# Layer 0 of a gated linear recurrence: queries and gates evicted by Silu, keys made by GpSimd, and the order of the layer as a table

### What is the reference?

```python
def even_mixer(h, s0_a, s0_b, lb, w_in, gk_w, gk_b, gn_w, w_out):
    p = h @ w_in
    aq, ai, af_f, af_b, ag, bq, bk, bv, bg, bl_f, bl_b = jnp.split(p, EVEN_SPLIT_IDX, axis=-1)
    def log_forget(a):      # log(lb + (1 - lb) * sigmoid(a))
        return jnp.logaddexp(jnp.log(lbf), jnp.log1p(-lbf) + jax.nn.log_sigmoid(a.astype(jnp.float32)))
    lf_f = hd(log_forget(af_f), H_A)
    lf_b = hd(log_forget(af_b), H_A)
    o_a, st_a = bidir_scan(hd(jax.nn.silu(aq), H_A), (-jnp.expm1(lf_f), -jnp.expm1(lf_b)),
                           hd(ai, H_A), (lf_f, lf_b), s0_a)
    ...                     # GLA: 4 heads, keys shared by both directions, low-rank gates
    o = jnp.concatenate([o_a, o_b], axis=2)
    o = group_rms_norm(o, gn_w).astype(h.dtype) * jax.nn.silu(jnp.concatenate([ag, bg], axis=-1))
    return o @ w_out, st_a, st_b
```

### Which lines change?

Queries of passes 0 to 3 and all output gates are now evicted by one Silu on ScalarE; before, ScalarE wrote tanh(x/2) and VectorE multiplied (tanh + 1) by the bank, the factor one half being carried by other constants. The tanh of a decay gate is written into the key's buffer, the logarithm reads it from there, and GpSimd turns it into the key in place; before, ScalarE wrote tanh to the gate's buffer and then the affine key from it. The wait for the ends of the last scan moves from the tanh to the logarithm. The order of all four engines in layer 0 is a written table instead of the scheduler's result.

```diff
-    ...            (the scheduler: durations, dependencies, rings, priorities)
+    return {eng: [(w[0],) + tuple(int(c, 16) for c in w[1:]) for w in text.split()] for eng, text in ORDER.items()}
...
+ORDER = { "PE": ..., "ACT": """
+        h00 h02 h06 h04 h20 h22 a00 h24 h26 L000 v05 s7 s5 s4 v04 s6 e1 g000 b00 v00 b02 g020 a02 h10 q00 L020 h12 v01 L001 X000 L021 h14 X001 h16 a10 g100
+        l40 q01 q02 b01 a01 L011 v02 L010 L100 T000 T001 X011 X020 v10 g010 X010 v14 v03 A00 b11 T011 g110 a12 X021 L120 l41 b10 L111 L101 b12 q11 T021 T010
+        a11 g120 L110 L121 X111 T020 A02 v13 l42 X100 q12 O000 q10 O010 b21 R010 v11 X101 T100 X121 O020 T111 A10 L211 X110 A12 R000 v15 b20 T101 g220 a20 b22
...
+    "POOL": """
+        E000 E020 C001 C000 Z10 C010 E010 C011 E011 E001 C020 A00 E021 Z11 W2 B00 C021 K000 V2 K011 C101 E100 C111 A02 K001 C110 K010 C100 E101 E111 E110 C120
...
 unit0 (ScalarE):
-                elif u[0] == "g" or (u[0] == "q" and n < 4):
-                    i = halved.index(u)
-                    if i >= 2:
-                        act.wait_ge(*d_u0.at(halved[i - 2]))
-                    eng.activation(out=tq[i % 2], in_=bank[:, :], func=AF.Tanh, scale=0.5).then_inc(*a_u0.up(u))
+                elif u[0] == "g":
...
+                    eng.activation(out=sg[half][:, 512 * u[2]:512 * u[2] + 512], in_=bank[:, :], func=AF.Silu).then_inc(*a_u0.up(u))
+                elif u[0] == "q" and n < 4:
...
+                    eng.activation(out=qr[u[2]], in_=bank[:, :], func=AF.Silu).then_inc(*a_u0.up(u))
                 elif u[0] in "ab":
                     d, q = "ab".index(u[0]), u[2]
                     if n:
-                        act.wait_ge(*g_x.at(("E", n - 1, q, d)))
                         act.wait_ge(*d_m0.at(("M", n - 1, q, d)))
-                    eng.activation(out=lr[d][q], in_=bank[:, :].rearrange("p (c t) -> p c t", t=128), func=AF.Tanh, scale=0.5).then_inc(*a_u0.up(u))
-                    act.wait_ge(*a_u0.at(u))
-                    act.wait_ge(*d_set.at("lbn"))
-                    eng.activation(out=kr[d][q].rearrange("p (c t) -> p c t", t=128), in_=lr[d][q], func=AF.Identity, scale=lbt[:, 16 + n:17 + n], bias=lbt[:, 4 + n:5 + n]).then_inc(*a_kk.up(u))
+                    eng.activation(out=kr[d][q], in_=bank[:, :], func=AF.Tanh, scale=0.5).then_inc(*a_u0.up(u))
 logs0 (ScalarE):
-                    act.wait_ge(*a_kk.at(gate0(p, q, d)))
-                    eng.activation(out=lr[d][q], in_=lr[d][q], func=AF.Ln, scale=lbt[:, 4 + p:5 + p], bias=lbt[:, 8 + p:9 + p]).then_inc(*a_l0.up(e))
+                    act.wait_ge(*a_u0.at(gate0(p, q, d)))
+                    act.wait_ge(*d_set.at("lb2"))
+                    if p:
+                        act.wait_ge(*g_x.at(("E", p - 1, q, d)))
+                    eng.activation(out=lr[d][q], in_=kr[d][q].rearrange("p (c t) -> p c t", t=128), func=AF.Ln, scale=lbt[:, 4 + p:5 + p], bias=lbt[:, 8 + p:9 + p]).then_inc(*a_l0.up(e))
 unit0 (VectorE), q and g:
-                eng.scalar_tensor_tensor(out=dst, in0=tq[halved.index(u) % 2], scalar=1.0, in1=bank[:, :], op0=ALU.add, op1=ALU.mult).then_inc(*d_u0.up(u))
 products (VectorE):
-                    dve.wait_ge(*d_u0.at(("q", p, q)))
-                    dve.wait_ge(*a_kk.at(gate0(p, q, d)))
+                    dve.wait_ge(*a_u0.at(("q", p, q)))
+                    dve.wait_ge(*g_c.at(("C", p, q, d)))
 GpSimd:
+            def keys0(e):
+                _, p, q, d = e
+                pool.wait_ge(*a_l0.at(("L", p, q, d)))
+                pool.wait_ge(*d_set.at("lbn"))
+                eng.tensor_scalar(out=kr[d][q], in0=kr[d][q], scalar1=lbt[:, 16 + p:17 + p], scalar2=lbt[:, 4 + p:5 + p], op0=ALU.mult,
+                                  op1=ALU.add).then_inc(*g_c.up(e))
```

More of the change, by code:

```diff
@@ L100 @@
 ADA = [(1, 0), (1, 1), (1, 2), (1, 3), (0, 4), (0, 5)]
-LAG = 0.2
-def plan0():
[L109 to L228, removed]
-            vs = [at("ACT", ("v", values0(p, s)[0], 2 * q + i)) for s in ss for i in range(2)]
-            gain = ("ACT", ("A", p, 2)) if q == 2 else ("POOL", ("B", p, 0))
-            add("PE", ("K",) + e, 0.26 if p < 4 else 0.45, at("ACT", ("T",) + e), after("PE", "K"), (gain, -0.5), *vs)
-            take("bank", 8, ("PE", ("K",) + e), ("DVE", ("K",) + e))
-            ends = (q, d) in ((2, 0), (2, 1), (1, 0), (0, 1))
-            old = [at("POOL", ("K", p - 1, q_, d), 6.0) for q_ in ([2] if q == 2 else [0, 1])] if p else []
-            add("DVE", ("K",) + e, 1.2 if q == 2 else 1.72, at("PE", ("K",) + e), after("DVE", "K"), (gain, LAG), *old)
-            old = [at("PE", ("O", p - 1, q, s)) for s in subs(p - 1)] if p else []
-            add("POOL", ("K",) + e, 1.3 if q == 2 else 2.5 if ends else 1.1, at("DVE", ("K",) + e), after("POOL", "K"), *old)
-        for q in (2, 0):
-            qs = [2] if q == 2 else [0, 1]
-            add("POOL", ("A", p, q), 1.2, *([at("POOL", ("E", p, q_, d)) for q_ in qs for d in range(2)] + ([at("ACT", ("A", p - 1, q))] if p else [])))
-            add("ACT", ("A", p, q), 0.25, at("POOL", ("A", p, q)), *[at("POOL", ("K", p - 1, q_, d)) for q_ in qs for d in range(2) if p])
-        add("POOL", ("B", p, 0), 0.3, at("ACT", ("A", p, 0)))
-        for q in QORD:
-            for s in ss:
-                e = (p, q, s)
-                old = at("PE", ("R", p - 1, q, s)) if p and s in subs(p - 1) else None
-                add("PE", ("O",) + e, 0.62, (("DVE", ("g", p, q, s)), -1.5), old, *[at("PE", ("h", q_, kc)) for q_ in (0, 1) for kc in range(8)],
-                    *([at("DVE", ("S", p, q, d, s)) for d in range(2)] + [at("POOL", ("K", p, q, d)) for d in range(2)]))
-                take("bank", 8, ("PE", ("O",) + e), ("DVE", ("O",) + e))
-                add("ACT", ("O",) + e, 0.6, at("PE", ("O",) + e), old, *[at("PE", ("h", q_, kc)) for q_ in (0, 1) for kc in range(8)])
-                add("DVE", ("O",) + e, 0.75, at("ACT", ("O",) + e), at("DVE", ("g", p, q, s)))
-                late = at("ACT", ("L", p + 1) + QD[-1], 0.0) if p < 5 else None
-                add("PE", ("R",) + e, 0.3, at("ACT", ("O",) + e), *early([late] if late else []))
-                take("bank", 8, ("PE", ("R",) + e), ("ACT", ("R",) + e))
-                add("ACT", ("R",) + e, 1.42, at("PE", ("R",) + e), late)
-                take("rr", 2, ("ACT", ("R",) + e), ("POOL", ("R",) + e))
-                add("POOL", ("R",) + e, 1.3, at("ACT", ("R",) + e), at("DVE", ("O",) + e))
-    done5 = at("DVE", ("M", 5) + QD[-1])
-    for h in range(2):
-        add("POOL", ("w", h), 1.0, done5)
-    for c in range(2):
-        for hf in range(2):
-            add("PE", ("n", c, hf), 0.5, at("DVE", ("m", 0, 5)), at("PE", ("n", 0, hf)) if c else None)
-            add("ACT", ("n", c, hf), 0.6, at("PE", ("n", c, hf)), *[at("PE", u) for u in units0(4) if u[0] in "qkg"])
-            take("bank", 8, ("PE", ("n", c, hf)), ("ACT", ("n", c, hf)))
-    for i, b in enumerate(last_blocks):
-        prev = last_blocks[i - 1]
-        for hf in range(2):
-            rs = [at("POOL", ("R", p, b // 4, s)) for p in range(6) for s in subs(p)]
-            gate = (0 if b < 8 else 1, hf)
-            add("PE", ("J", b, hf), 1.78, at("POOL", ("Q", hf), 10.0), (("ACT", ("n",) + gate), -1.5), *(rs + early([done5])))
-            add("DVE", ("J", b, hf), 0.7, at("PE", ("J", b, hf)), at("ACT", ("n",) + gate), at("DVE", ("Y", prev), 0.0) if i else done5)
-            take("bank", 8, ("PE", ("J", b, hf)), ("DVE", ("J", b, hf)))
-        stored = [at("POOL", ("K", 5) + qd) for qd in ((2, 0), (2, 1), (1, 0), (0, 1))[0 if i < 4 else 2:2 if i < 4 else 4]]
-        add("SP", ("D", b), 2.0, done5, at("PE", ("m", 0, 5)) if i >= 4 else None, *stored, *([at("DVE", ("N", last_blocks[i - 4])), at("ACT", ("Y", last_blocks[i - 4]), 4.0)] if i >= 4 else []))
-        add("DVE", ("Y", b), 1.25, at("DVE", ("J", b, 0)), at("DVE", ("J", b, 1)), at("SP", ("D", b), 4.0))
-        add("ACT", ("Y", b), 1.8, at("DVE", ("Y", b)))
-        left = [at("PE", (k, 5) + qd) for k in "TK" for qd in QD] + [at("PE", ("S", 5) + qd + (s,)) for qd in QD for s in range(2)]
-        old = [] if i < 1 else left if i < 4 else [at("PE", ("O", 5, q, s)) for q in range(3) for s in range(2)]
-        add("DVE", ("N", b), 0.75, at("ACT", ("Y", b)), *old)
-    for q in QORD:
-        for kc in range(8):
-            k, us = ("H", q, kc), [at("PE", u) for u in units0(5) if u[0] not in "yz"]
-            add("PE", k, 0.26, *[at("DVE", ("N", 4 * q + j)) for j in range(4)])
-            add("ACT" if kc % 2 == 0 else "DVE", k, 0.8, at("PE", k), at("DVE", ("m", 1, 3), 1.0), *us)
-            take("bank", 8, ("PE", k), ("ACT" if kc % 2 == 0 else "DVE", k))
-    after_, way = {k: [] for k in node}, {}
[L290 to L296, removed]
-            x = stack[-1]
-            todo = [y for y, _ in after_[x] if y not in way]
-            if todo:
-                stack += todo
-                continue
```

(149 more changed lines are left out.)

11 lines of the change are left out of this document (3 added, 8 removed), and 4 rows, old and new, of the table EARLIER.

### Where does the old version spend its time?

The page is one execution under the profiler, slowest core; times in us unless marked ns, Lnnn a source line. Parts: engine busy times, 40 slices in busy tenths (PEclk is TensorE's granted clock), DMA queues, the critical chain, the costliest instruction groups (busy, mean ns, idle before and its releaser), DMA issues.

```text
span 738.5 us, 14458 instructions; the slowest of 8 cores (732.2 to 738.5 us)
## 1 busy us (share of the span) xinstructions
PE 627.3 (85%) x4528; PEld 367.5 (50%) x4528; DVE 468.6 (63%) x815; ACT 501.1 (68%) x864; POOL 225.9 (31%) x278
## 2 busy tenths in 40 slices
PE   0146997877977888999899988999999999998895
PEld 0134465453543445577435455566466565654442
DVE  0322635877896887876847894275575575656766
ACT  2627989888998686876726473376766775758575
POOL 5000010353353536225443000203224134123473
PEclk9998999889998797999869899999999999999988
DMA  8998034250554301303995947512154342524634
GB/s 241 179 183 191 1 72 86 49 103 8 103 99 82 77 12 41 66 6 65 158 230 203 256 174 123 92 51 44 51 122 71 81 94 35 116 74 142 204 155 171
DMA packets 41798, 79.58 MB, mean 108 GB/s; under 512 B 3534, under 2 KB 28778, under 8 KB 38908
## 3 DMA queue, kind: packets, MB, share of 16 engines
...
...
## 4 chain that ended last, share of the span: by engine, by line
PE 73%; ACT 9%; DVE 6%; DMA 6%; issue 5%; another core or an unknown queue 1%; POOL 0%; DVEq 0%; ACTq 0%; POOLq 0%
PE P L832 18%; DMA mem<-ada_w 6%; PE P L1008 5%; PE P L962 4%; PE O L832 4%; PE S L832 4%; PE X L832 2%; PE X L962 2%; PE Y L962 2%; PE O L962 2%; PE Y L832 2%; PE S L848 2%; PE O L1102 2%; PE P L937 2%; PE S L962 1%
## 5 line engine op out<-in xcount | busy, mean ns | idle before, releaser
L832 PE MATMUL P<-hT,mem 128*128 128x512 bf16 x712 | 166.8, 382 | 8.0 <-ACT mem L1359 4.0
L832 PEld LDWEIGHTS P<-hT,mem 128*128 128x128 bf16 x712 | 68.2, 98 | 85.2 <-issue 13.8
L2113 POOL TENSOR_TENSOR mem<-mem 128x512 bf16<-128x512 f32 x24 | 27.8, 1157 | 137.6 <-ACT mem L1450 131.2
L1686 DVE TENSOR_TENSOR_SCAN mem<-consts_sb,mem 128x516 f32<-128x516 f32 x36 | 47.4, 1316 | 3.7
L2025 POOL TENSOR_TENSOR xe<-mem,zero 128x8 f32<-128x8 f32 x36 | 9.7, 269 | 124.8 <-DVE mem L1686 124.7
L1848 DVE TENSOR_TENSOR mem<-P,mem 128x512 bf16<-128x512 f32 x32 | 21.9, 684 | 39.1 <-PE P L832 39.1
L1008 PE MATMUL P<-mem,hT 128*128 128x256 bf16 x384 | 45.4, 273 | 0.2 <-DVE mem L1851 0.2
L832 PE MATMUL S<-hT,mem 128*128 128x512 bf16 x168 | 44.5, 418 | 0.0
L2083 POOL TENSOR_TENSOR ogT<-ogT,mem 128x512 bf16<-128x512 bf16 x24 | 31.7, 1324 | 38.8 <-ACT mem L1361 34.7
L832 PE MATMUL O<-hT,mem 128*128 128x512 bf16 x136 | 35.7, 413 | 5.5 <-ACT mem L1359 4.8
L1870 DVE TENSOR_TENSOR mem<-S,mem 128x512 bf16<-128x512 f32 x48 | 32.8, 685 | 11.8 <-PE S L1080 11.8
(11 more groups left out here) (401 smaller groups left out, 1559.1 us busy)
## 6 DMA issues: line engine op xcount, KB each, us to landing
...
```

The source lines that it names most:

```text
L832: mm = eng.matmul(bank[:, :], lhsT=W[:, kc, c0:c0 + 128], rhs=hT[:, kc, tok0:tok0 + 512], start=kc == 0, stop=kc == 7)
L1686: eng.tensor_tensor_scan(out=lx[d][q], data0=starts, data1=lx[d][q], initial=0.0, op0=ALU.mult, op1=ALU.add if (d == 0) == (p < 4) else AL ...
L2113: eng.tensor_tensor(out=rs1, in0=r1[n % 2], in1=gates(h)[:, p * 512:(p + 1) * 512], op=ALU.mult).then_inc(*g_w.up((h, p)))
```

### What were the times without the change?

| | before |
|---|---|
| median time of 3 runs | 740.1 us |
| time of the profiled execution | 739.98 us |
| span of its slowest core | 738.5 us |
| spans of the eight cores | 732.2 to 738.5 us |
| busy share of the span: TensorE, ScalarE, VectorE, GpSimd | 85%, 68%, 63%, 31% |
| mean granted TensorE clock, slowest core | 0.937 |

### Faster or slower?

The edit saved 3.7% of the run time.

The kernel after takes 713.65 us (median of 8 runs; before, 740.95 us in the 10 runs beside them). The ratio to before is 0.9626, with a 95% interval from 0.9607 to 0.9646: 27.7 us less, where 8 us were forecast. A difference in us is the ratio's distance from 1 times the kernel before's 740 us or so.

What follows compares the result with a forecast made beforehand. TensorE was taken to bound layer 0, mostly held up by ScalarE. From 740.1 us, 8 us (40% of ScalarE's 19.5 us) and nothing more for VectorE came off, giving about 732 us, range 722 to 743.

Steps and rivals of the forecast that it cites:

- TensorE's idle time there: Layer 0: TensorE bounds the stage, busy 272 of 317 us, with about 45 us idle, mostly held up by ScalarE.
- let the layer end at 372 us: The change was said to act in layer 0, from about 55 to 372 us of the span.
- the low granted clock: Layer 0, 220 to 280 us: the granted clock is down to 0.81; no time was assigned to it.
- the 19.5 us of affine keys: ScalarE, layer 0: 24 affine key evictions between tanh and logarithm go; 40% of their 19.5 us, 8 us, was counted.
- nothing more for VectorE, whose work overlaps: VectorE, layer 0: 36 multiplications of 0.68 us, about 24 us, go; no gain was counted from them.
- the 24.8 us that VectorE sat idle: VectorE's idle time for the handshake from ScalarE, said to go with the multiplications; no gain was counted.
- the count of table loads: ScalarE, layer 0: table changes stay about 40, read by eye, if Silu and Tanh are served by one table.
- 27 us for 24 key operations: GpSimd, layer 0: 24 affine operations at about 1.13 us add 27 us, with 207 us free; seldom ends a wait.
- The other way that it feared: ScalarE: Silu and Tanh don't share a table; twenty loads, 26 us, against 19.5 saved; about 744 us; slower overall 0.21.

### Why the prediction of 732 us was wrong

The kernel went from 740.95 to 713.65 us, 27.7 us less by the ratio, where 8 us were forecast. The main cause is that 36 multiplications left VectorE, and with them their hand-over from ScalarE, in an order that suits it; neither does it alone. With tanh and multiplication put back in the new kernel, 16.5 of the 27.7 us were gone; with the affine keys put back on ScalarE instead, nothing that can be told from the error. The new order with the old operations gained 6.0 us. The new operations in the old order lost 17.5 us, and gained 5.9 us with tanh in Silu's place (a kernel that leaves out the product with the input), which brought the table loads of layer 0 back from 65 to the 36 of before. Both together gained 27.7 us. The table splits layer 0 of the traces (us, slowest core of each) by the starts of the first and the last scan:

| kernel | first scan begins | to the last scan | from there to layer 1 |
|---|---|---|---|
| before | 73.7 | 267.2 | 109.3 |
| after | 62.5 | 259.5 | 98.7 |
| new order, old operations | 63.9 | 276.5 | 101.4 |
| old order, new operations | 71.0 | 296.0 | 107.0 |
| old order, new operations, tanh for Silu | 72.4 | 268.9 | 106.4 |
| after, but keys on ScalarE | 61.3 | 259.1 | 100.6 |
| after, but tanh and multiplication | 62.1 | 274.6 | 103.4 |
| after, with VectorE load added | 62.5 | 269.7 | 102.3 |

The new order saves about 10 us ahead of the first scan, by putting the first gate's logarithm in front of a sum of squares that waits for its input, and 8 us behind the last scan. With the multiplications on VectorE it gives 9 us back between the scans. The multiplications alone make that stretch 15 us longer (274.6 with them put back, 259.5 without), independent VectorE work in their places 10 us (269.7). In the old order the lighter VectorE doesn't shorten it (268.9 against 267.2).

Point by point:

- The prediction placed the change in layer 0 and called TensorE's idle time there the thing to be won. That held: layer 1 kept its 289 us, and 20.1 of the 29.4 us won in layer 0 were idle time. But it let the layer end at 372 us, where it reaches to 450 us, and 10.6 us of the gain came behind the last scan. It named the low granted clock and gave it no term in the sum. Another 9.3 us came as shorter busy time at a granted clock of 0.92 instead of 0.89.
- It counted 8 us, the whole forecast, for the 19.5 us of affine keys that leave ScalarE, the engine that it took to hold TensorE up at 81% busy. That term was mis-sized. With the keys put back on ScalarE and all else as after, the ratio was 0.9638 against 0.9626, 0.9 us and within the error: ScalarE's extra 17 us of work fitted into its idle time. The same step was worth 5.2 us while VectorE still had the multiplications (ratio 0.9849 with the keys on GpSimd, 0.9919 with them on ScalarE). What a removal gives depends on what else has gone.
- It counted "nothing more for VectorE, whose work overlaps", and nothing for the 24.8 us that VectorE sat idle for ScalarE's tanh. This is the step that failed most. With tanh and the multiplication put back and all else as after, the kernel took 727.49 us, a ratio of 0.9849: 16.5 of the 27.7 us gone. Bare VectorE work in the same places (29.1 us, which no step of the layer waits for) took away 10.4 us (5 to 16), and by the mean over the eight cores the kernel was about 7 us faster with it (715.0 us) than with tanh and multiplication (721.9 us), which is about what the hand-over costs. VectorE runs its list in order, so an operation delays the scans, products and state updates behind it, though before the change the engine was only 72% busy in layer 0 (287 of 400 us).
- It gave the written order no term, only the count of table loads. Alone it gained 6.0 us; with it the lighter VectorE gave more than in the old order.
- GpSimd was priced at 27 us for 24 key operations, and took 27.6. It caused no loss that can be told from the error, as forecast: with the keys on ScalarE the ratio was the same, and only the mean over the cores some 2 us less.
- The other way that it feared, Silu and tanh on different tables and some 744 us, did not come true (and its terms, 26 us of loads against 19.5 us saved, give 746.6 us in full or 742.7 us at 40%, not 744): in the trace after, a tanh follows a Silu without a load, and layer 0 has 40 loads where about 40 were forecast. The real conflict is Silu against the exponential. The old lists alternate tanh and exponentials freely. With Silu there they need 65 loads in place of 36, and with tanh in its place and nothing else changed the kernel was 23 us faster. The new lists keep Silu and exponentials apart.

What stays open: which part of the hand-over costs its 7 us, VectorE's wait for the tanh, ScalarE's for the buffer behind it, or the PSUM bank held meanwhile. The places of the multiplications in the new list were taken from a trace; better places might cost less. The sum of 6.0 and 5.9 us falls short of 27.7, and no run shows which wait of the old order keeps the lighter VectorE from paying there.
